# Block ends without a wait for gathers, weights loaded one stage ahead, and no picks at a merge's last step

**Profile.** One profiled execution on the slowest core, in us unless ns is written; L12 is line 12 of the kernel. 1 busy time (PEld: TensorE's weight loads), 2 busy tenths in 40 slices (PEclk: granted clock), 3 DMA queues, 4 the chain that ended last, 5 costly groups with the idle time before them and its releaser, 6 DMA issues. The chain is left out here.

```text
span 4035.1 us, 31929 instructions
## 1 busy us (share of the span) xinstructions
PE 3159.4 (78%) x10192; PEld 1839.2 (46%) x10192; DVE 2609.8 (65%) x5466; ACT 761.1 (19%) x1798; POOL 1236.4 (31%) x1030
## 2 busy tenths in 40 slices
PE   7797366578667398576797656699999999999995
PEld 4385233245334153242353335555555555555553
DVE  2203734597649562781285699588887887888786
ACT  1101112152221120340122115411111111111111
POOL 0001311334323221320142237443443443443442
PEclk9798678758888599767898878899999999999998
DMA  2234345568961544555597504999999999999997
GB/s 103 79 146 151 138 161 215 211 221 356 364 230 48 196 172 176 219 193 165 180 400 273 189 21 100 246 416 416 402 414 416 416 414 405 411 416 416 398 415 271
DMA packets 328712, 1067.34 MB, mean 265 GB/s; under 512 B 127442, under 2 KB 154722, under 8 KB 242146
## 3 DMA queue, kind: packets, MB, share of 16 engines
q0 software_dynamic: 95728, 687.91, 42.9%
q1 hardware_dynamic: 227426, 368.98, 25.8%
q10 hardware_dynamic: 5392, 8.42, 0.6%
HBM read 1015.95 MB, written 49.27 MB: 264 GB/s over the span
## 5 line engine op out<-in xcount | busy, mean ns | idle before, releaser
L213 POOL DMA_INDIRECT lk_rows<-in_expert_uv,lk_ids x640 | 956.7, 1495 | 2024.5 <-DVE lk_sums L254 1927.0
L223 DVE SCALAR_TENSOR_TENSOR lk_rows<-lk_rows,lk_z_rows 128x1024 f32<-128x1024 f32 x648 | 779.0, 1220 | 206.5 <-DMA lk_rows<-in_expert_uv,lk_ids 198.7
L254 DVE SCALAR_TENSOR_TENSOR lk_sums<-lk_rows,lk_weights,lk_sums 128x1024 f32<-128x1024 f32 x647 | 829.7, 1282 | 38.9 <-DVE lk_sums L254 2.3
L2068 PE MATMUL ps<-ex_a,ex_v 128*128 128x384 f32 x2048 | 679.6, 492 | 42.9 <-DVE accT L2103 27.2
L2055 PE MATMUL ps<-zT_C,ex_u 128*128 128x384 f32 x2048 | 673.8, 490 | 47.4 <-DMA ex_u<-in_expert_uT 30.7
L2068 PEld LDWEIGHTS ps<-ex_a,ex_v 128*128 128x128 f32 x2048 | 390.7, 192 | 327.4 <-DVE accT L2103 41.2
L2055 PEld LDWEIGHTS ps<-zT_C,ex_u 128*128 128x128 f32 x2048 | 391.9, 192 | 323.9 <-DMA ex_u<-in_expert_uT 31.3
L231 ACT ACTIVATE lk_weights<-lk_weights 128x2 f32<-128x2 f32 x324 | 65.9, 203 | 1592.6 <-DVE lk_rows L223 1592.2
L2103 DVE TENSOR_TENSOR accT<-accT,ps 128x384 f32<-128x384 f32 x248 | 126.8, 546 | 89.8 <-PE ps L2068 89.8
L236 ACT ACTIVATE lk_weights<-lk_weights,lk_gates 128x1 f32<-128x1 f32 x640 | 153.5, 287 | 10.5
L528 PE MATMUL ps<-w_ret_C,zT_C 128*128 128x512 f32 (+1 forms) x256 | 113.9, 604 | 15.3 <-PEq L346 15.3
(11 more groups left out here) (579 smaller groups left out, 3881.9 us busy)
## 6 DMA issues: line engine op xcount, KB each, us to landing
ex_u<-in_expert_uT SPq DMA_DIRECT2D x128, 512.0 KB, 15.9
ex_v<-in_expert_v SPq DMA_DIRECT2D x128, 512.0 KB, 13.0
gate_scratch<-ga_stage SPq DMA_DIRECT2D x6, 4096.0 KB, 23.3
ex_gates<-gate_scratch SPq DMA_DIRECT2D x128, 192.0 KB, 9.5
mgA_w<-in_w_merge SPq DMA_DIRECT2D x8, 1792.0 KB
mgB_w<-in_w_merge SPq DMA_DIRECT2D x8, 1792.0 KB, 11.4
mgC_w<-in_w_merge SPq DMA_DIRECT2D x8, 1792.0 KB, 11.4
lk_rows<-in_expert_uv,lk_ids POOLq DMA_INDIRECT x640, 10.8
```

The source lines that it names most:

```text
L213: pool.indirect_dma_start(out=self.slot[:, s, :], out_offset=None, in_=self.a["expert_uv"], in_offset=bass.IndirectOffsetOnAxis(ap=index, ...
L223: self.nc.vector.scalar_tensor_tensor(out=u, in0=u, scalar=1.0, in1=self.z[:, t % 2, :], op0=ALU.mult, op1=ALU.mult, accum_out=self.w[:, t ...
L254: self.nc.vector.scalar_tensor_tensor(out=total, in0=v, scalar=w, in1=total, op0=ALU.mult, op1=ALU.add).then_inc(self.added, 1)
L2068: last = nc.tensor.matmul(ps[:, HB + m % FB, 0:DENSE], V[:, s, m * P:(m + 1) * P], A[:, s, :], start=(c == 0), stop=(c == GC - 1))
```

**Starting point.**

| what | value |
|---|---|
| median of 3 runs | 4034.05 us (4031.0 to 4039.27) |
| the profiled execution | 4036.88 us, span 4035.1 us |
| PE busy | 3159.4 us (78%), 10192 matmuls |
| DVE busy | 2609.8 us (65%) |
| POOL busy | 1236.4 us (31%) |
| ACT busy | 761.1 us (19%) |
| DMA | 1067.34 MB, mean 265 GB/s |
| gathers (q0) | 687.91 MB |
| mean granted PE clock | 0.867 of full |

**Reference program.**

```python
z = rms_norm(x, g_mix)
rq, rk, rv, aq, ak, av, ga, gb = split(z @ w_in)
r_out = rms_norm(retention(rotate(rq), rotate(rk), rv))      # 4 heads, chunks of 128
a_out = rms_norm(diff_attention(rotary(aq), rotary(ak), av)) # 4 heads, two 64-wide maps
m = sigmoid(ga) * (r_out @ w_br_ret) + sigmoid(gb) * (a_out @ w_br_att)
h = x + m @ w_out
z2 = rms_norm(h, g_ffn)
# PEER: product keys over 128^2 one-neuron experts, 8 heads, top 16
ids, gate = top16(z2 @ w_query, sub_keys)
f = sum_k gelu(z2 . expert_u[ids_k]) * gate_k * expert_v[ids_k]
y = rms_norm(h + f, g_final)
```

**Change tried.**

1. Every `Block` but the last is opened with `no_gpsimd_drain=True`: at its end POOL does not wait for the DMAs that it has issued. Gathers of one stage may then still be in flight in the next; their landing is counted by kept semaphores, which the picks wait for as before.
2. A class `Ahead` holds kept semaphores for all weights, and the loads are issued from the stage in front: `w_ret` of B and C at the end of the routing of the part before; `w_att` in retention, when the last tile's v is projected (it is placed over `w_ret`); the first two slices of `w_merge` in the attention stage of A and B (C's merge still loads them at its own start); `w_out` at the end of the merge's list; three slices of `w_query` and `sub_keys` at the end of the residual's list, in front of its wait for the stored rows. `w_query` has three buffers (`WB = 3`) in place of four.
3. The merge hosts no picks at its last step, on POOL, ACT and DVE. B's and C's merges so advance by 21 batches in place of 24, and six more batches are left for the expert stage.
4. In C's retention the last chunk takes the first two banks of the samples' projection as `following`.

```diff
-    def block(self):
-        return self.enter_context(self.nc.Block())
+    def block(self, last=False):
+        return self.enter_context(self.nc.Block(no_gpsimd_drain=not last))
...
+class Ahead:
+    def __init__(self, a, numbers):
+        self.a = a
+        self.ret, self.att, self.out, self.merge, self.query = ([numbers.keep(f"{n}_loaded{b}") for b in range(k)] for n, k in (
+            ("w_ret", WR // BANK), ("w_att", WA // BANK), ("w_out", 2), ("w_merge", 2), ("w_query", WB)))
+        self.sub_keys = numbers.keep("sub_keys_loaded")
+    def load_ret(self, sp, part, b):
+        cols = slice(b * BANK, (b + 1) * BANK)
+        sp.dma_start(part.w_ret[:, :, cols], self.a["w_ret"][:, :, cols]).then_inc(self.ret[b], 16)
...
 # norm_phase, SP
-                    weights(0)
-                    weights(1)
-            for b in range(2, WR // BANK):
-                weights(b)
+            if OPENING:
+                for b in range(WR // BANK):
+                    ahead.load_ret(sp, half, b)
+                sp.wait_ge(s_exp, 3)
...
 # retention_phase, SP
             sp.dma_start(kdec[:, :], a["ret_kdec"]).then_inc(s_tab, 16)
+            sp.wait_ge(v_ready, len(half.tiles))
+            for b in range(WA // BANK):
+                ahead.load_att(sp, half, b)
             if HAS_ROWS:
                 sp.wait_ge(state_kept, M)
                 sp.dma_start(a["o_ret_p"].rearrange("h k v -> k h v"), state[:, :, :]).then_inc(stored, 16)
...
 # retention_phase, PE
-            chunk(M - 1)
+            chunk(M - 1, (lambda banks: project(M, banks, NS)) if HAS_ROWS else None)
             if HAS_ROWS:
-                project(M, range(PROJ), NS)
+                project(M, range(2, PROJ), NS)
...
 # attention_phase, SP
             sp.dma_start(gain[:, :], a["g_subln"]).then_inc(s_tab, 16)
+            if ahead:
+                for k in range(2):
+                    ahead.load_merge(sp, half, k)
...
 # merge_phase, SP
-            for k in range(KD):
+            for k in range(0 if from_start else 2, KD):
                 if k >= 2:
                     sp.wait_ge(ready, nb * (k - 1))
-                sp.dma_start(w[:, k % 2, :, :], a["w_merge"][k]).then_inc(w_in[k % 2], 16)
+                ahead.load_merge(sp, half, k)
+            for b in range(2):
+                ahead.load_out(sp, half, b)
...
 # merge_phase, POOL, then ACT and DVE
-                look.on_pool(pool, PER * len(steps))
+                look.on_pool(pool, PER * (len(steps) - 1))
...
-                if look:
+                if look and n < len(steps) - 1:
                     look.on_act(act, PER)
...
 # residual_phase, SP
-            w_out.load(sp, 0)
-            w_out.load(sp, 1)
...
             store(*tiles[-1])
+            ahead.load_query(sp, half, 0)
+            ahead.load_query(sp, half, 1)
+            ahead.load_sub_keys(sp, half)
+            ahead.load_query(sp, half, 2)
             for u in range(2):
                 sp.wait_ge(z_out[u], 16 * sum(v == u and rows_wanted(t) for i, v, it, t, lo, rows in tiles))
...
 # routing_phase, SP
+            for n in range(WB, 2 * PH):
+                sp.wait_ge(q_ready[(n - WB) % 2], (n - WB) // 2 + 1)
+                ahead.load_query(sp, half, n)
+            if following:
+                for b in range(WR // BANK):
+                    ahead.load_ret(sp, following, b)
...
 # final_phase
-        block = ctx.block()
+        block = ctx.block(last=True)
```

More of the change, by code:

```diff
@@ L340, in build, with norm_phase @@
         numbers.done()
-def norm_phase(nc, a, ps, ident, mem, half, lam, w_ret, w_ret_in, look):
+def norm_phase(nc, a, ps, ident, mem, half, lam, ahead, look):
     OPENING = half.norm == 0
@@ L731, in _ @@
         def _(sp):
-            for b in range(3):
-                cols = slice(b * BANK, (b + 1) * BANK)
-                sp.dma_start(W[:, :, cols], a["w_att"][:, :, cols]).then_inc(s_w[b], 16)
             for d_, s_ in ((cosa, "att_cos"), (sina, "att_sin")):
@@ L1344, in _, with merge_phase @@
                                     gain[:, 0:1], 1.0 - LAM_INIT, ALU.mult, ALU.mult).then_inc(a_kept, 1)
-class OutWeights:
-    def __init__(self, a, mem, numbers, half):
-        self.a = a
-        self.cols = [mem.place(f"w_out{half.name}{b}", [P, KD, BANK], half.res) for b in range(2)]
-        self.loaded = [numbers.keep(f"w_out_loaded{half.name}{b}") for b in range(2)]
-    def load(self, sp, b):
-        sp.dma_start(self.cols[b][:, :, :], self.a["w_out"][:, :, b * BANK:(b + 1) * BANK]).then_inc(self.loaded[b], 16)
-def merge_phase(nc, a, ps, mem, half, w_out, look):
-    NW = 2 * KD + KD + AH
+def merge_phase(nc, a, ps, mem, half, ahead, from_start, look):
     nb, TB = len(half.blocks), max(hi - lo for lo, hi in half.blocks)
@@ L1395, in _ @@
                 if b == 0:
-                    pe.wait_ge(w_in[k % 2], 16 * (k // 2 + 1))
+                    pe.wait_ge(ahead.merge[k % 2], 16 * (KD // 2 * half.index + k // 2 + 1))
                 if n >= 2:
@@ L1511, in product @@
                 for b in range(2):
-                    pe.wait_ge(w_out.loaded[b], 16)
+                    pe.wait_ge(ahead.out[b], 16 * (half.index + 1))
                     for c in range(KD):
-                        last = nc.tensor.matmul(ps[0:rows, 2 * u + b, :], m[:, c, :], w_out.cols[b][:, c, :],
+                        last = nc.tensor.matmul(ps[0:rows, 2 * u + b, :], m[:, c, :], half.w_out[b][:, c, :],
                                                 start=(c == 0), stop=(c == KD - 1))
@@ L1696, in queries @@
                 w = (2 * h + c) % WB
-                pe.wait_ge(w_in[w], 16 * ((2 * h + c) // WB + 1))
+                pe.wait_ge(ahead.query[w], 16 * (len(range(w, 2 * PH, WB)) * half.index + (2 * h + c) // WB + 1))
                 if h:
@@ L1721, in _ @@
             queries(0, 0)
[L1722 removed]
+            pe.wait_ge(ahead.sub_keys, 16 * (half.index + 1))
             scores(0, 0)
```

102 lines of the change are left out of this document (54 added, 48 removed).

**Estimate beforehand.** Bytes bound the expert stage, with PE 2 to 4% behind; chains inside blocks and waits at their ends bound the front. 82.1 - 4 + 69.0 + 21.5 + 12.2 - 30.2 + 1.4 + 3.6 = 155.6 us saved: 3879 us, range 3848 to 3925.

**Effect.** Run time went down by 3.6%.

| | us | runs |
|---|---|---|
| kernel before, median | 4036.0 (4031.0 to 4039.3) | 4 |
| changed kernel, median | 3891.6 (3885.4 to 3893.6) | 4 |
| ratio | 0.9641, 95% interval 0.9624 to 0.9657 | |
| profiled execution of the changed kernel | 3893.6, its span 3891.8 | 1 |

The change saves 144.4 us; 155.6 were forecast, and the number of rival C (3892) is the one that came out. In the two profiled executions, 4036.9 and 3893.6 us, the difference is 143.3. Up to the first row of the expert stage the change saves 188.9 us (2592.8 to 2403.9), where the sum has 185.8 (155.6 with the 30.2 of the debt added back). The expert stage then takes 1455.4 us for 1410.9, 44.5 more, where the sum has 30.2. The other 1.1 us stand in the last stage.

What follows compares the result with a forecast made beforehand.

Steps and rivals of the forecast that it cites:

- rival C: Expert stage: paced by DVE's alternation of picks and expert work, the returned picks cost 43 us; kernel 3892 us; chance 11%.
- the sum: Whole kernel: all gains and losses of the forecast added together, 155.6 us saved.
- the debt: Expert stage: six batches from the merges return as 12 gathers, 12.6 MB, costing 30.2 us at 416 GB/s.
- part 1: Block ends: no wait for gathers gains 82.1 us, less 4 us charged at two attention starts.
- what is late next: After block ends: landings of about 9 us stay hidden under PE work, except attention's mask, charged 2 us at two starts.
- part 4: Merge ends of B and C: no picks at the last step gains 8.9 and 5.7, less 1.2 each: 12.2 us.
- Rival D: Block starts: gathers in flight meet the next block's loads, half the drains' gains (39 us) return as waits; 3918 us; 14%.
- part 7: Three residual starts: PE's clock may hold after a short gap; half taken, a gain of 3.6 us.
- part 2: Ten block starts: weights loaded a stage early end PE's waits for them, a gain of 69.0 us.
- part 3: Norm of B: with w_ret already in, the queue fault on the third x tile goes, a gain of 21.5 us.
- the prediction's own sign for this stage: Expert stage length: 1439 us with 201 batches if the forecast holds, 1409 if picks are free, 1452 if paced by DVE.
- part 6: Retention of C: v ready 9.1 us sooner, but stores queue behind 6.3 MB of loads; net gain 1.4 us.

Runs made afterwards that it cites:

- The 76.2 us of the experiment: Changed kernel with POOL's wait for its gathers put back at every block end: 3967.8 us, ratio 0.9827.
- the experiment gives 21.3: Changed kernel with w_ret of B and C loaded in their norm again, as before the change: 3915.0 us, ratio 0.9698.
- the stages with 187 to 198 batches: Changed kernel with merge C's last picks back (198), both merges' (195), or also mask kept, stores first, eight batches in sample stage (187): 3884.6, 3881.6, 3846.0 us.

**Why the prediction was right, point by point.**

**Right: the ends (part 1), by errors that cancel.** The wait was POOL's, and it went: SP opens every block of B that had such an end within 0.4 us of DVE's last step, and those of C except the two that wait for stores. But the sum prices an end from POOL's last issue, and it is DVE's last step that opens the next block once the wait is gone, with POOL's last issue still running. In norm of B, before the change and after it:

```profile
529.80 2.68 DVE L254 SCALAR_TENSOR_TENSOR lk_sums<-lk_rows,lk_weights,lk_sums 128x1024 f32<-128x1024 f32 x2
```

```profile
478.11 2.68 DVE L296 SCALAR_TENSOR_TENSOR lk_sums<-lk_rows,lk_weights,lk_sums 128x1024 f32<-128x1024 f32 x2
479.67 1.94 POOL L255 DMA_INDIRECT lk_rows<-in_expert_uv,lk_ids  x1 [6.24 <-DVE lk_sums L296]
```

So that end was 9.5 us from DVE's last step to the next block, and not the 7.46 of the earlier trace rows, and it is 0.35 us now. From there the nine ends sum to 94.7 us for the 80.5 of the sum. Against these 14 us more stand what the waits had covered. The end of projection C now waits 7.6 us for the samples' stores, and the start of attention B waits 9.4 us for its mask, 2.5 before, so 7 us for the 2 charged (attention C shows 3.1 and costs nothing more). The sum had no term for the stores: "what is late next" was answered for DVE's picks and the mask, not for SP's own stores. All told, the eleven ends less the mask gave some 81 us for the 78 forecast, in part by luck. The 76.2 us of the experiment are not a test of that sum: at the end of merge C nothing comes back there, as part 4 had already taken it, and the two residuals lose more. Rival D's mechanism, a load late among gathers, is seen in the mask's 7 us for its 39, and DVE's waits for gathers just after a block's start stay at 3.1 us or less.

**Right in size: the clock (part 7).** PE's first 64 products of the three residuals take 84.8 us for 89.1, so 4.3 for the 3.6 forecast. The picture behind it is too simple: in residual A, 2.2 us of idle time in front left the clock at 1.00, the level of 2.4 GHz, for the first 6 us in the changed kernel (27.7 us), and 2.1 us gave 0.72, between the two levels, with the waits back (29.4 us).

**Right: the weights (part 2).** PE's first row follows within 0.1 us of the block's start in nine of the ten blocks and 0.9 in routing A, and only merge C waits for its weights (7.3 us behind SP's first row, 7.6 forecast). This is read from the rows; no run has these loads back at their old places. PE waits for query weights only at the first of routing A, 0.9 us behind the block's start.

**Right: norm of B (part 3).** 69.1 to 37.0 us is 32.1. With the end's 7.2 that leaves 24.9 for 21.5, and with the 9.2 of its end from DVE's last step 22.9; the experiment gives 21.3 for the weights' move by itself.

**Right in sum, wrong in parts: the merge tails (part 4).** From PE's end to the next block: 21.6 to 2.8 us in B, where parts 1 and 4 together say 18.6 less; 18.8 to 2.8 in C, where they say 15.9 less. The 1.2 us charged for w_out in each weren't seen. But the split between the two parts holds in one order only. The picks were written down as 12.2 - 30.2, a loss of 18. They lose 10 in the change, because with the waits gone they would meet w_out's bytes and hold the end of merge B for 18.5 us, and 7 alone, because most of the end's wait goes with them.

**Wrong in size: the debt (part 5).** The term that missed is this one: 30.2 us forecast, 44.5 measured. By the prediction's own sign for this stage, 1439 us for the forecast and 1452 for C, the 1455.4 us say C. Bytes are the larger part of the price, but (a) the bytes were counted from the gathers alone, 12.6 for 14.15 MB, because the change of tile at pick 256 also falls into the stage; (b) they were priced at 416 GB/s, the best window of the earlier trace rows, where the stages with 187 to 198 batches differ by 414 on average; together 34.2 us; (c) the other 9 to 10 us go beyond bytes. Their cause stays open: the stage answers to bytes (31.6 us for 24.4 MB) and to DVE's work (16.8 us for half of it), with PE busy 187 to 189 of 200 us, and no run splits the three. Rival C's price, 7.2 us per batch, fits the total, and its reason is right in part. A pace by batches alone would make the price even, and it runs from 8.0 to 1.8 us. From the Trainium skill's 358 GB/s (DMA: Bandwidth & Descriptors, "Where 436 GB/s comes from") the estimate for 14.15 MB is 40 us, nearer to the total, but the stage holds 408 to 416 GB/s here and 413 to 414 with DVE's work halved.

**Nearly right: retention of C (part 6).** v is ready and w_att issued at 1374.36, where the changed kernel's time makes it 1374.5. The stores are issued by 1388.69 and the block ends at 1397.55, about 3 us later than worked out. Projection C so opens 22 us after retention's last product, for 18 to 21. From retention's first row to projection's first product it is 158.9 us for 157.4, a loss of 1.5 for a gain of 1.4.

**Not forecast.** The sample stage grows by 4.2 us; I have no cause for it, and it also grew (182.9 us) in the kernel before without the last picks. The front as a whole comes out 3.1 us better than its terms. The misses in it, samples' stores -7.3, sample stage -4.2, mask -3 and retention C -2.9, some 17 us, are made up by the 14 us that the ends were longer than their price and by a few us at the merge tails; that they so nearly cancel is luck.

**What to carry to other kernels.**

When a wait at a block's end goes, price it from the step that will open the next block without it, and list all that lay under it: the small loads at the next start, and the stores that the same block waits for. When two edits shorten the same end, price them together, and then each with the other already made: here leaving out the last picks looked like a gain at the merge and was a loss of 7 to 10 us in either order, while eight batches in a stage with an idle DVE and half-idle transfers gained 22 us. And in a full stage count all bytes that more work brings, changes of tile with them, and expect a price above those bytes where two engines stand close behind.

**What the runs showed of the hardware.**

- A small load behind large ones costs its issuer time, not only its own landing: SP stood 7.44 us on the issue of a 64 KB mask behind 8.4 MB of weights, 16.58 on an x tile behind 4.2 MB, and 0.43 when the mask went first.
- A 64 KB and a 0.5 KB load that start among landing gathers took 9.4 us until DVE could use them, for 2.5 without gathers about, in the kernel before and with the waits back. The 4.4 us of the nearest row were too low a bound.
- The fullest stretches of this kernel move 412 to 416 GB/s, over 200 to 400 us: taking work from DVE raises the mean of a 400 us window only from 411 to 414.
- In the last 60 us of the expert stage PE is nearly idle for 15 us: it is busy 3.9 of them in the changed kernel (below), and 1.9 to 6.2 of the emptiest 15 us in every version. The eight loads that open the samples' tile lie just before it in the changed kernel. I did not try to move them.

```profile
3814.30:3829.30 15.00, 3.90 (x13) 1.96 (x11) 14.26 (x22) 2.80 (x11) 9.61 (x8) 0.70 0.98 369
```
